# Stick-breaking attention summed by parts, its kept shares left in the scores' bank

## The chip, the cores and the metric

One core of one Trainium2 chip. The metric is the time of one execution of the kernel on the device, in microseconds, as the median of several runs. The core has a matrix engine (TensorE, "PE"; its weight loads are listed as "PEld"), VectorE ("DVE"), ScalarE ("ACT"), GpSimd ("POOL") and SyncE ("SP", which starts the transfers). Each works through its own queue in order; semaphores connect them.

## What is computed

Two layers on 1024 positions of width 1024, in fp32. The first has windowed attention and a gated delta rule, then a feed-forward block; nothing of it changes. The second projects its input to eleven groups of columns, mixes three branches (pooling, convolution, stick-breaking attention) and merges them through gates. The part around the change is the third branch, with 8 heads of 64 columns:

```python
def stick_breaking_attention(q, k, v):
    ...
    def block(args):
        qi, i = args
        logits = jnp.einsum('bqhd,bkhd->bhqk', qi.astype(jnp.float32), kf) * scale
        q_pos = i * Q_BLOCK + jnp.arange(Q_BLOCK)
        mask = key_pos[None, :] < q_pos[:, None]
        log_keep = jnp.where(mask, jax.nn.log_sigmoid(-logits), 0.0)
        later = lax.cumsum(log_keep, axis=3, reverse=True) - log_keep
        weights = jnp.where(mask, jnp.exp(jax.nn.log_sigmoid(logits) + later), 0.0)
        return jnp.einsum('bhqk,bkhd->bqhd', weights, vf)
```

With s = sigmoid(logit), the weight of key k for a query is s(k) times the product of 1 - s(j) over the later keys j before the query. If B(k) is the product of 1 - s(j) from k up to the query, the weight is B(k+1) - B(k).

## The kernel before

The work is written as named steps, one function per step and engine. A planner (`settle`) goes through all steps with a cost per instruction (`Rehearsal`) and a rank per step, and sorts each engine's queue: of the steps that could start next it takes the one that could start first, then the one of lower rank. The resulting orders are fixed in the program. Matrix products of the projections have rank 9 and stand where nothing else can start. `SHIFT` moves the rank of single steps.

The second layer begins with 16 column tiles of projections that are taken whole (`mm`, `mp`; lines 633 to 637 for all projections), then 24 pairs of tiles in a form with seven products for eight (`gp`; lines 861 to 865). The tiles come as `sk` 0, `sq` 0, `sk` 1, `sq` 1, `sv` 0, `sv` 1, `sk` 2, `sq` 2, `sv` 2, `sk` 3, `sq` 3, `sv` 3, `sg` 0 to 3; `sq`, `sk`, `sv` i are queries, keys and values of the pair i of heads, and `sg` the branch's gate. Each tile has two halves; after the first four products, two banks (0 and 1) rotate, and a bank is free again when VectorE's evacuation `evd` has copied it out. The evacuation of `sq` and `sk` of pair 2 and 3 overwrites the buffers of pair 0 and 1 and waits for that pair's last block.

The attention runs by pairs i of heads (a = 0, 1), query blocks qb = 0 to 7 and pieces of at most 512 keys: one piece for the blocks 0 to 3, two for the others, from the right to the left, 12 pieces a pair, 48 in all. The steps of a piece are:

- `sl` (PE, lines 916 to 930): the scores of both heads into banks 2 and 4 or 3 and 5, in turns by the piece's number; on the diagonal block a product with a mask adds -1e30 from the query on.
- `sg` (ACT, lines 1313 to 1326): per head, the sigmoid of the scores into `odds` (line 1321), and from that 1 - odds into `keep` (line 1326, counted by the semaphore as a second part). `odds` has room for two pieces, `keep` for two blocks.
- `ss` (DVE, line 1946): the running product of `keep` from the right, in place, started from the piece on its right.
- `sw` (POOL, line 2179): `odds` times the `keep` of the next key; these are the weights.
- `st` (PE, line 940) and `stc` (ACT, line 1000, which is the line of all copies of that engine): two key blocks of both heads are transposed into bank 6 and copied out. Bank 6 is the only one for transposes ("tr").
- `sv` (PE, line 958): weights times values, summed over the keys into bank 7; `so` (DVE, line 1954) copies a block's result into `yS`, and `s_out` (SP) stores a pair.

The values of a pair are transposed once (`vt`, line 670, and `vc`) from a staging buffer into which `evd` (line 1704) has put them; no `st` of a pair stands before its `vt`. The `gp` of the first tiles use banks 2 to 7 and wait until the attention has left them (`two_bank_free`). GpSimd also makes the low halves of the weights (`wlo`, `vl`; line 2063 for all of that kind).

## Time and profile before

| | us |
|---|---|
| median of 3 runs | 2292.34 |
| lowest and highest | 2290.48, 2293.79 |
| profiled execution | 2289.84 |
| its span, first to last instruction | 2288.0 |
| PE busy in it | 2228.6 (97%) |
| DVE, POOL, ACT busy | 1525.7, 1213.5, 1083.4 |
| mean granted TensorE clock | 0.991 |

The profile lists what each engine did and what ended the idle time before an instruction (its releaser). The granted clock is a share of the full one: 1.00 is 2.4 GHz and 0.50 is 1.2 GHz, the two levels that there are. Matmuls overlap, so the durations of single ones add up to more than the time that they take.

### The profile page before, as it was taken

The numbers are of one execution on the slowest core, as the hardware profiler recorded it, in microseconds if no ns is written. First come the engines' busy times: TensorE is split into PE (matmuls) and PEld (weight loads), VectorE is DVE, ScalarE is ACT, GpSimd is POOL, SyncE is SP. The second block draws the span as 40 slices with busy tenths as digits, with TensorE's granted clock in tenths as the row PEclk, the third lists the DMA queues.
The fourth block names the chain that finished last, engine by engine and source line by source line (L and its number), as shares of the span: only waits on it lengthen the run. The fifth ranks groups of instructions, "written<-read, shape, count | busy, mean of one in ns | idle before, by whom it ended". The sixth has DMA issues, their size and how long they took to land.

```text
span 2288.0 us, 31164 instructions
## 1 busy us (share of the span) xinstructions
PE 2228.6 (97%) x11281; PEld 1769.6 (77%) x11281; DVE 1525.7 (67%) x1961; ACT 1083.4 (47%) x1966; POOL 1213.5 (53%) x792
## 2 busy tenths in 40 slices
PE   9999989999999999999999989998999999999999
PEld 6778867677878888888887756676778888888886
DVE  7865768776597554689439966566686575545745
ACT  5554157675364555444446366554222342225653
POOL 2212145444257666657767355544457795556663
PEclk9999999999999999999999999998999999999999
DMA  4113353344325443855452300011311543348554
GB/s 160 38 45 99 120 179 109 98 127 168 111 89 193 159 153 135 308 172 166 150 170 83 120 19 29 28 47 51 111 65 56 183 153 125 111 136 291 184 171 147
DMA packets 153764, 289.43 MB, mean 126 GB/s; under 512 B 34915, under 2 KB 44387, under 8 KB 153612
## 3 DMA queue, kind: packets, MB, share of 16 engines
q1 hardware_dynamic: 153612, 287.44, 38.0%
q8 instruction: 90, 1.47, 0.3%
q14 instruction: 62, 0.51, 0.1%
HBM read 207.88 MB, written 79.51 MB: 126 GB/s over the span
## 4 chain that ended last, share of the span: by engine, by line
PE 87%; DVE 5%; ACT 3%; POOL 2%; issue 2%; DMA 1%; SPq 0%; DVEq 0%; POOLq 0%; ACTq 0%
PE bank L861 15%; PE bank L865 15%; PE bank L863 15%; PE bank L633 10%; PE bank L637 10%; PE bank L635 10%; PE bank L710 2%; ACT t L1000 2%; PE bank L940 2%; PE bank L927 2%; PE bank L958 1%; POOL t L2063 1%; PE bank L830 1%; POOL t L2179 1%; PE bank L848 1%
## 5 line engine op out<-in xcount | busy, mean ns | idle before, releaser
L2063 POOL TENSOR_TENSOR t<-t,t 128x512 fp32r<-128x512 f32 (+1 forms) x539 | 861.8, 1610 | 805.9 <-ACT t L1000 787.0
L1000 ACT ACTIVATE t<-t 128x512 fp32r<-128x512 f32 (+2 forms) x734 | 468.8, 662 | 754.1 <-PE bank L865 351.3
L861 PE MATMUL bank<-t,t 128*128 128x512 f32 x1568 | 614.5, 392 | 5.4 <-DVE t L1797 4.6
L865 PE MATMUL bank<-t,t 128*128 128x512 f32 x1568 | 611.1, 390 | 0.9 <-DVE t L1425 0.9
L863 PE MATMUL bank<-t,t 128*128 128x512 f32 x1568 | 611.2, 390 | 0.0
L633 PE MATMUL bank<-t,t 128*128 128x512 f32 x1072 | 431.0, 402 | 0.2 <-ACT t L1000 0.2
L637 PE MATMUL bank<-t,t 128*128 128x512 f32 x1072 | 418.9, 391 | 1.3 <-DVE t L1425 0.7
L635 PE MATMUL bank<-t,t 128*128 128x512 f32 x1072 | 418.1, 390 | 1.5 <-POOL t L2063 1.5
L861 PEld LDWEIGHTS bank<-t,t 128*128 128x128 f32 x1568 | 295.0, 188 | 68.6 <-DVE t L1797 5.0
L865 PEld LDWEIGHTS bank<-t,t 128*128 128x128 f32 x1568 | 295.0, 188 | 63.4 <-DVE t L1425 1.7
L863 PEld LDWEIGHTS bank<-t,t 128*128 128x128 f32 x1568 | 295.1, 188 | 62.4 <-issue 1.0
L1000 ACT ACTIVATE t<-bank 128x512 f32<-128x512 f32 (+3 forms) x264 | 148.8, 580 | 249.5 <-PE bank L940 86.6
L1425 DVE TENSOR_TENSOR t<-t,t 128x512 fp32r<-128x512 f32 x192 | 192.5, 1022 | 76.9 <-ACT t L1000 76.2
L633 PEld LDWEIGHTS bank<-t,t 128*128 128x128 f32 x1072 | 201.6, 188 | 49.9 <-issue 10.3
L637 PEld LDWEIGHTS bank<-t,t 128*128 128x128 f32 x1072 | 201.3, 188 | 46.8 <-DVE t L1425 1.5
L635 PEld LDWEIGHTS bank<-t,t 128*128 128x128 f32 x1072 | 201.7, 188 | 44.2 <-issue 3.2
L2013 DVE TENSOR_TENSOR t<-t,bank 128x512 f32<-128x512 f32 x168 | 112.3, 682 | 143.9 <-PE bank L865 143.3
L2179 POOL TENSOR_TENSOR t<-t,t 128x512 f32<-128x512 f32 (+4 forms) x96 | 111.5, 1179 | 104.1 <-DVE t L1946 104.1
L1946 DVE TENSOR_TENSOR_SCAN t<-t,t 128x512 f32<-128x512 f32 (+3 forms) x96 | 123.9, 1315 | 62.1 <-ACT t L1326 61.7
L1416 DVE TENSOR_TENSOR t<-t,t 128x512 f32<-128x512 f32 x55 | 73.2, 1331 | 27.6 <-ACT t L1373 16.4
L1443 DVE SCALAR_TENSOR_TENSOR t<-t,t,t 128x1024 f32<-128x1024 f32 x48 | 76.3, 1593 | 14.2 <-ACT t L1000 12.9
L1713 DVE TENSOR_TENSOR t<-t,bank 128x512 f32<-128x512 f32 x48 | 32.9, 686 | 62.5 <-PE bank L637 61.1
(244 smaller groups left out, 2532.4 us busy)
## 6 DMA issues: line engine op xcount, KB each, us to landing
t<-in_w SPq DMA_DIRECT2D x87, 512.0 KB, 3.5
hid_scr<-t SPq DMA_DIRECT2D x112, 256.0 KB, 2.1
t<-hid_scr SPq DMA_DIRECT2D x112, 256.0 KB, 2.7
t<-in_wf SPq DMA_DIRECT2D x80, 256.0 KB, 3.2
t<-in_wf SPq DMA_DIRECT2D x36, 512.0 KB, 4.1
g_scr<-t SPq DMA_DIRECT2D x36, 512.0 KB, 2.9
t<-g_scr SPq DMA_DIRECT2D x72, 256.0 KB, 3.5
t<-in_wo SPq DMA_DIRECT2D x24, 512.0 KB, 3.6
```

The lines of the kernel that those rows point to most:

```text
L633: e.matmul(ps[:, :], hi[:, w, :], XH[:, x, hs], start=k == 0, stop=False)
L635: e.matmul(ps[:, :], lo[:, w, :], XH[:, x, hs], start=False, stop=False)
L637: last = e.matmul(ps[:, :], hi[:, w, :], XL[:, x, hs], start=False, stop=k == j.nk - 1)
L861: e.matmul(ps, hi, XH, start=start, stop=False)
L863: e.matmul(ps, lo, XH, start=False, stop=False)
L865: return e.matmul(ps, hi, XL, start=False, stop=stop)
L1000: return e.activation(out, in_, ACT.Copy, **kw)
L1425: return tt(out, x, high.bitcast(F32), ALU.subtract)
L1946: e.tensor_tensor_scan(x, x, one_c.broadcast_to([128, k1 - k0]), start, ALU.mult, ALU.mult).then_inc(*tick("ss", a, i, p_))
L2013: tt(out, old, banks[TWO_BANKS[(7 * i + n) % 6]][:, :], ALU.add).then_inc(*tick("qd", i, x))
L2063: return e.tensor_tensor(out, x, high.bitcast(F32), ALU.subtract)
L2179: e.tensor_tensor(odds, odds, M.keep[a][qb % 2][:, k0 + 1:k0 + 1 + n], ALU.mult).then_inc(*tick("sw", a, i, p_))
```

## The change

The attention's sum is written by parts: with B(k) as above and v(-1) = 0, a query's result is the sum over k up to the query of B(k) (v(k-1) - v(k)), plus the query's own v. The weights themselves are no longer formed.

- `sg` is one instruction: it writes sigmoid(-score) back into the scores' bank. The mask adds +1e30 (`farq`), so that masked shares are 0.
- `ss` scans that bank from the right into `keep`: state = share x state + z. For the block's own piece z is the buffer `zr`, with a 1 at the query's own key, and the start is 0; for the other pieces z is 0 and the start is the value on the right. It waits for the transposes (`st`) of two blocks before.
- `sw` and `odds` are gone. `st` transposes `keep` itself and waits for `ss`; the next but one `sl`, and the first four `gp`, wait for `ss` in place of the sigmoids.
- `sv`'s evacuation goes to `yS`, where the values stay, and from the third pair on waits for the store of the pair two before. `vd` (GpSimd) makes the differences of neighbouring values from there, and `vt` transposes these. `so` adds the sum to the values in `yS`.
- `zr` (DVE) fills the buffer of zeros and ones once. The staging buffers no longer have a place for `sv`, so the other tiles' places move.

The diff, without the lists of step names and semaphores:

```diff
--- before.py
+++ after.py
@@ -433,7 +433,7 @@
         self.u3 = self.q1
 
         self.pairs = [dict(q=at(145 + 12 * i, [128, S]), k=at(149 + 12 * i, [128, S]), v=at(153 + 12 * i, [128, 8, 128])) for i in range(2)]
-        self.odds, self.keep = many(169, 4, 2, [128, 2, 512]), [many(177 + 8 * a, 4, 2, [128, S]) for a in range(2)]
+        self.vd, self.zr, self.keep = at(169, [128, S]), at(173, [128, 512]), [many(177 + 8 * a, 4, 2, [128, S]) for a in range(2)]
         self.wT, self.yS = many(193, 2, 4, half), [at(201, [128, S]), at(120.25, [128, S])]
         self.padded = many(108, 4.0625, 3, [128, S + 16])
         self.stage = [x[:, 16:16 + S] for x in self.padded]
@@ -601,7 +601,7 @@
 
         seen = o + rest
         self.whole = o
-        self.stg = {k: n for n, k in enumerate([k for k in seen if k[0] not in ("sq", "sk")])}
+        self.stg = {k: n for n, k in enumerate([k for k in seen if k[0] not in ("sq", "sk", "sv")])}
 
     def evacuations(self, b):
         return [("ev", b)] if self.jobs[b].kind == "o" else [("evd", b)]
@@ -904,8 +904,8 @@
 
     def vt(i, g):
         ps = tr_bank("vt", i, g)
-        q.wait_ge(*[done("evd", B.at["sv", i, f]) for f in range(2)])
-        transposes(ps, M.stage[B.stg["sv", i] % 3], g).then_inc(*tick("vt", i, g))
+        q.wait_ge(done("vd", i))
+        transposes(ps, M.vd, g).then_inc(*tick("vt", i, g))
 
     def pm(g, f):
         last = [b for b in range(B.last["P4"] + 1) if B.jobs[b].bank == f][-1]
@@ -918,7 +918,7 @@
         n, set_, P = 12 * i + p_, p_ % 2, M.pairs[i % 2]
         q.wait_ge(*[done(*x) for x in K.first_use("sl", i, p_)])
         if n >= 2:
-            q.wait_ge(*[part("sg", (a, *K.piece_before(n, 2)), 1) for a in range(2)])
+            q.wait_ge(*[done("ss", a, *K.piece_before(n, 2)) for a in range(2)])
         q.wait_ge(*[done("evd", B.at[k, i, f]) for k in ("sq", "sk") for f in range(2)])
         q.wait_ge(done("mask"), done("evd", B.at["sk", 1, 0]))
         own = k1 == 128 * (qb + 1)
@@ -933,11 +933,11 @@
     def st(i, qb, g):
         p_ = K.piece_of(qb, g)
         ps = tr_bank("st", i, qb, g)
-        q.wait_ge(done("sw", 0, i, p_), done("sw", 1, i, p_))
+        q.wait_ge(done("ss", 0, i, p_), done("ss", 1, i, p_))
         for a in range(2):
             for n in range(min(2, qb + 1 - 2 * g)):
-                o, k = 256 * a + 128 * n, 128 * (2 * g + n) - PIECES[p_][1]
-                last = e.transpose(ps[:, o:o + 128], M.odds[a][:, p_ % 2, k:k + 128], ident)
+                o, k = 256 * a + 128 * n, 128 * (2 * g + n)
+                last = e.transpose(ps[:, o:o + 128], M.keep[a][qb % 2][:, k:k + 128], ident)
         last.then_inc(*tick("st", i, qb, g))
 
     def sv(i, p_):
@@ -1303,7 +1303,7 @@
     def mask():
         q.wait_ge(done("c1"), done("gn", 1, 7))
         copy(M.mask[0][:, :], C("ident"))
-        copy(M.mask[1][:, :], C("negq")).then_inc(*tick("mask"))
+        copy(M.mask[1][:, :], C("farq")).then_inc(*tick("mask"))
 
     def vc(i, g):
         q.wait_ge(done("vt", i, g))
@@ -1313,17 +1313,9 @@
     def sg(a, i, p_):
 
         qb, k0, k1 = PIECES[p_]
-        n, odds = 12 * i + p_, M.odds[a][:, p_ % 2, 0:k1 - k0]
+        z = banks[2 + 2 * a + p_ % 2][:, 0:k1 - k0]
         q.wait_ge(done("sl", i, p_))
-        if n >= 2:
-            i0, p0 = K.piece_before(n, 2)
-            q.wait_ge(*[done("st", i0, PIECES[p0][0], g) for g in K.groups(p0)])
-        e.activation(odds, banks[2 + 2 * a + p_ % 2][:, 0:k1 - k0], ACT.Sigmoid).then_inc(*tick("sg", a, i, p_))
-        q.wait_ge(part("sg", (a, i, p_), 1))
-        if i or qb >= 2:
-            i0, qb0 = (i, qb - 2) if qb >= 2 else (i - 1, qb + 6)
-            q.wait_ge(*[done("sw", a, i0, p0) for p0, piece in enumerate(PIECES) if piece[0] == qb0])
-        e.activation(M.keep[a][qb % 2][:, k0:k1], odds, ACT.Identity, scale=-1.0, bias=one_c).then_inc(*tick("sg", a, i, p_))
+        e.activation(z, z, ACT.Sigmoid, scale=-1.0).then_inc(*tick("sg", a, i, p_))
 
     def stc(i, qb, g):
         x = K.stick.index((i, qb, g))
@@ -1698,7 +1690,13 @@
             else:
                 q.wait_ge(done("fb", 6, 15))
             ts(M.pairs[j.arg % 2][j.kind[1]][:, c], ps[:, :], 0.125 if j.kind == "sq" else 1.0, None, ALU.mult).then_inc(*tick("evd", b))
-        elif j.kind in ("sv", "sg", "pg", "cg"):
+        elif j.kind == "sv":
+            if j.arg >= 2:
+                q.wait_ge(done("s_out", j.arg - 2))
+            else:
+                q.wait_ge(*[done(*x) for x in (K.p3_out if j.arg else K.p3_end)])
+            e.tensor_copy(M.yS[j.arg % 2][:, c], ps[:, :]).then_inc(*tick("evd", b))
+        elif j.kind in ("sg", "pg", "cg"):
             n = B.stg[j.kind, j.arg]
             q.wait_ge(*[done(*x) for x in K.stage_freed(n)])
             e.tensor_copy(M.stage[n % 3][:, c], ps[:, :]).then_inc(*tick("evd", b))
@@ -1938,20 +1936,30 @@
 
         qb, k0, k1 = PIECES[p_]
         keep = M.keep[a][qb % 2]
-        q.wait_ge(done("sg", a, i, p_))
+        q.wait_ge(done("sg", a, i, p_), done("zr"))
         if k1 < 128 * (qb + 1):
             q.wait_ge(done("ss", a, i, p_ - 1))
-        x = keep[:, k0:k1][:, ::-1]
-        start = keep[:, k1:k1 + 1] if k1 < 128 * (qb + 1) else 1.0
-        e.tensor_tensor_scan(x, x, one_c.broadcast_to([128, k1 - k0]), start, ALU.mult, ALU.mult).then_inc(*tick("ss", a, i, p_))
+        if i or qb >= 2:
+            i0, qb0 = (i, qb - 2) if qb >= 2 else (i - 1, qb + 6)
+            q.wait_ge(*[done("st", i0, qb0, g) for g in range(qb0 // 2 + 1)])
+        own = k1 == 128 * (qb + 1)
+        x = banks[2 + 2 * a + p_ % 2][:, 0:k1 - k0][:, ::-1]
+        z = M.zr[:, 512 - (k1 - k0):512][:, ::-1] if own else M.zr[:, 0:1].broadcast_to([128, k1 - k0])
+        start = 0.0 if own else keep[:, k1:k1 + 1]
+        e.tensor_tensor_scan(keep[:, k0:k1][:, ::-1], x, z, start, ALU.mult, ALU.add).then_inc(*tick("ss", a, i, p_))
+
+    def zr():
+
+        q.wait_ge(*[done(*x) for x in K.p3_end])
+        q.wait_ge(done("c1"))
+        e.memset(M.zr[:, 0:384], 0.0)
+        e.tensor_copy(M.zr[:, 384:512], ident).then_inc(*tick("zr"))
 
     def so(i, qb):
         q.wait_ge(done("sv", i, K.piece_of(qb, 0)))
-        if i >= 2:
-            q.wait_ge(done("s_out", i - 2))
-        else:
-            q.wait_ge(*[done(*x) for x in (K.p3_out if i else K.p3_end)])
-        e.tensor_copy(M.yS[i % 2][:, 128 * qb:128 * qb + 128], banks[7][:, 0:128]).then_inc(*tick("so", i, qb))
+        q.wait_ge(*[done("evd", B.at["sv", i, f]) for f in range(2)])
+        y = M.yS[i % 2][:, 128 * qb:128 * qb + 128]
+        tt(y, banks[7][:, 0:128], y, ALU.add).then_inc(*tick("so", i, qb))
 
 
 
...
@@ -2170,15 +2178,17 @@
         q.wait_ge(done("cz", i), *[done(*x) for x in K.two_done("gb", i)])
         e.tensor_tensor(M.yC[i][:, :], M.yC[i][:, :], M.stage[B.stg["gb", i] % 3], ALU.mult).then_inc(*tick("yg", i))
 
-    def sw(a, i, p_):
-
-        qb, k0, k1 = PIECES[p_]
-        n = min(k1, 128 * qb + 127) - k0
-        odds = M.odds[a][:, p_ % 2, 0:n]
-        q.wait_ge(done("ss", a, i, p_))
-        e.tensor_tensor(odds, odds, M.keep[a][qb % 2][:, k0 + 1:k0 + 1 + n], ALU.mult).then_inc(*tick("sw", a, i, p_))
-
-    return dict(zx=zx, yg=yg, sw=sw, wlo=wlo, lm=lm, tex=tex, sc=sc, ap=ap, zlo=zlo, vl=vl, ft1=ft1, ft4=ft4, fg=fg, hacp=hacp, bm1p=bm1p, blp=blp, ml=ml, ofp=ofp)
+    def vd(i):
+
+        y = M.yS[i % 2]
+        q.wait_ge(*[done("evd", B.at["sv", i, f]) for f in range(2)])
+        q.wait_ge(done("zr"))
+        if i:
+            q.wait_ge(done("vt", i - 1, 0), done("vt", i - 1, 1))
+        e.tensor_tensor(M.vd[:, 0:1], M.zr[:, 0:1], y[:, 0:1], ALU.subtract)
+        e.tensor_tensor(M.vd[:, 1:S], y[:, 0:S - 1], y[:, 1:S], ALU.subtract).then_inc(*tick("vd", i))
+
+    return dict(zx=zx, yg=yg, vd=vd, wlo=wlo, lm=lm, tex=tex, sc=sc, ap=ap, zlo=zlo, vl=vl, ft1=ft1, ft4=ft4, fg=fg, hacp=hacp, bm1p=bm1p, blp=blp, ml=ml, ofp=ofp)
 
 
 def sync_engine(e, q, K):
@@ -2552,7 +2562,7 @@
     def two_bank_free(self, n):
         if n >= 6:
             return self.two_read(n - 6)
-        return [("sg", a, 3, p) for a in range(2) for p in (10, 11)] if n < 4 else [("stc", 3, 7, g) for g in range(4)] + [("vc", 3, 1)] if n == 4 else [("so", 3, 7)]
+        return [("ss", a, 3, p) for a in range(2) for p in (10, 11)] if n < 4 else [("stc", 3, 7, g) for g in range(4)] + [("vc", 3, 1)] if n == 4 else [("so", 3, 7)]
 
     def two_place(self, c, k):
 
@@ -2780,7 +2790,7 @@
         if n < 3:
             return self.p3_out
         kind, i = self.stage_keys[n - 3]
-        return [{"cx": ("cz", i), "gc": ("zx", i), "gb": ("yg", i), "pv": ("pf", i), "sv": ("vc", i, 1)}.get(kind, ("g_out", kind, i))]
+        return [{"cx": ("cz", i), "gc": ("zx", i), "gb": ("yg", i), "pv": ("pf", i)}.get(kind, ("g_out", kind, i))]
 
     def branch_at(self, h, x):
         return 12 * h + ((8, 9, 10, 11, 0, 1, 2, 3, 4, 5, 6, 7).index(x) if h == 0 else x)
...
@@ -3113,6 +3123,7 @@
 
     B, add = K.bulk, p.add
     add("act", "mask")
+    add("dve", "zr", rank=4)
     add("sp", "plw")
     for k in range(3):
         add("dve", "wz", k, rank=6)
@@ -3146,6 +3157,7 @@
         for x in range(7):
             add("dve", "qd", i, x, rank=1)
     for i in range(4):
+        add("pool", "vd", i, rank=3)
         for g in range(2):
             add("pe", "vt", i, g, rank=5, ring="tr", frees=[("vc", (i, g))], behind=[("st", (i - 2, 7, 1))] if i >= 2 else ())
             add("act", "vc", i, g, rank=4)
@@ -3154,7 +3166,6 @@
             for a in range(2):
                 add("act", "sg", a, i, p_, rank=4)
                 add("dve", "ss", a, i, p_, rank=4)
-                add("pool", "sw", a, i, p_, rank=4)
             for g in K.groups(p_):
                 add("pe", "st", i, qb, g, rank=4, ring="tr", frees=[("stc", (i, qb, g))], behind=[("vt", (i, 0)), ("vt", (i, 1))])
                 add("act", "stc", i, qb, g, rank=3)
@@ -3298,7 +3309,7 @@
     c["tri1"] = (s >= t).astype(f)
     c["neg0"] = np.where(t >= s, 0, NEG).astype(f)
     c["neg1"] = np.where(t <= s, 0, NEG).astype(f)
-    c["negq"] = np.where(t < s, 0, NEG).astype(f)
+    c["farq"] = np.where(t < s, 0, -NEG).astype(f)
     c["own32"] = (s // 32 == t // 32).astype(f)
     q = np.arange(32)[None, :]
     for b in LEVELS[:TOP]:
```

## Rows read from the trace of the kernel before

**Rows 1.** the page's first part: busy time, share of the span, instructions of PE
```profile
PE 2228.6 (97%) x11281; PEld 1769.6 (77%) x11281; DVE 1525.7 (67%) x1961; ACT 1083.4 (47%) x1966; POOL 1213.5 (53%) x792
```

**Rows 2.** busy us (instructions) by engine, then PEclk, DMA share, GB/s, in four stretches
```profile
1278.00:1340.00 62.00, 61.78 (x322) 47.52 (x321) 51.76 (x65) 26.96 (x52) 23.59 (x16) 1.00 0.31 102
1340.00:1380.00 40.00, 32.92 (x234) 20.26 (x233) 24.79 (x25) 26.49 (x51) 22.74 (x21) 0.91 0.08 27
1380.00:1560.00 180.00, 178.79 (x1128) 126.87 (x1128) 113.59 (x125) 101.42 (x193) 89.26 (x68) 1.00 0.09 30
1560.00:1600.00 40.00, 31.61 (x175) 24.63 (x175) 23.10 (x23) 15.15 (x27) 21.89 (x15) 0.83 0.22 73
```

**Rows 3.** the same view of the two stretches at the lower clock
```profile
1354.50:1360.50 6.00, 5.81 (x28) 3.32 (x30) 3.44 (x4) 5.19 (x10) 2.07 (x2) 0.50 0.01 1
1570.80:1582.00 11.20, 8.41 (x47) 6.11 (x48) 6.85 (x7) 7.63 (x13) 7.92 (x7) 0.50 0.00 0
```

**Rows 4.** timeline at the projections' end: start, us, engine, line, operation [idle before <-releaser]
```profile
1547.15 0.62 ACT L1326 ACTIVATE t<-t,t 128x384 f32<-128x384 f32 x1
...
1566.05 4.11 DVE L1946 TENSOR_TENSOR_SCAN t<-t,t 128x384 f32<-128x384 f32 x2
...
1570.87 1.12 PE L940 MATMUL bank<-t,t 128*128 128x128 f32 x4 [5.67 <-POOL t L2179]
...
1581.78 2.15 DVE L1946 TENSOR_TENSOR_SCAN t<-t,t 128x512 f32<-128x512 f32 x1
1581.85 0.78 PE L861 MATMUL bank<-t,t 128*128 128x512 f32 x1
```

**Rows 5.** PE's waits: waiting line <- releaser, us in total, times, longest
```profile
PE bank L940 <- POOL t L2179: 8.1, 7, 5.7
...
PE bank L940 <- ACT t L1000: 4.3, 7, 0.7
```

**Rows 6.** groups by line, 1260 to 1610: busy us, mean ns | idle before
```profile
L2179 POOL TENSOR_TENSOR t<-t,t 128x512 f32<-128x512 f32 (+4 forms) x96 | 111.5, 1179 | 104.1 <-DVE t L1946 104.1
...
L1326 ACT ACTIVATE t<-t,t 128x512 f32<-128x512 f32 (+3 forms) x96 | 59.2, 616 | 3.1
...
L1000 ACT ACTIVATE t<-bank 128x512 f32<-128x512 f32 (+1 forms) x90 | 50.0, 555 | 98.0 <-PE bank L940 86.6 <-PE bank L670 6.8 <-PE bank L865 4.4
...
L1321 ACT ACTIVATE t<-bank 128x512 f32<-128x512 f32 (+3 forms) x96 | 45.9, 478 | 3.2 <-PE bank L940 2.5 <-PE bank L930 0.7
...
L1704 DVE COPY t<-bank 128x512 f32<-128x512 f32 x16 | 10.9, 684 | 19.0 <-PE bank L637 19.0
```

**Rows 7.** timeline of the stretch without products, one piece of 512 for head 0
```profile
1352.03 0.63 PE L940 MATMUL bank<-t,t 128*128 128x128 f32 x4 [0.78 <-POOL t L2179]
...
1353.34 0.66 PE L940 MATMUL bank<-t,t 128*128 128x128 f32 x4 [0.69 <-ACT t L1000]
...
1354.53 0.59 ACT L1321 ACTIVATE t<-bank 128x512 f32<-128x512 f32 x1
...
1355.15 0.72 ACT L1326 ACTIVATE t<-t,t 128x512 f32<-128x512 f32 x1
...
1355.91 1.28 DVE L1946 TENSOR_TENSOR_SCAN t<-t,t 128x512 f32<-128x512 f32 x1 [3.21 <-ACT t L1326]
...
1357.27 1.09 POOL L2179 TENSOR_TENSOR t<-t,t 128x512 f32<-128x512 f32 x1 [3.10 <-DVE t L1946]
```

**Rows 8.** VectorE's scan by form; the scan, a bank's sum by source: ns min/median/max
```profile
L1946 DVE TENSOR_TENSOR_SCAN t<-t,t 128x512 f32<-128x512 f32 x48 | 72.6, 1527 | 45.7 <-ACT t L1326 45.7
...
L1946 DVE TENSOR_TENSOR_SCAN t<-t,t x96: 393/1283/2799, 1282.2 to 1581.8; 128x512 f32<-128x512 f32 x48, 128x128 f32<-128x128 f32 x16, 128x256 f32<-128x256 f32 x16, 128x384 f32<-128x384 f32 x16
...
L2013 DVE TENSOR_TENSOR t<-t,bank x168: 670/682/690, 1588.4 to 2053.7; 128x512 f32<-128x512 f32 x168
```

**Rows 9.** timeline at the value transposes of pair 0
```profile
1309.38 2.94 POOL L2063 TENSOR_TENSOR t<-t,t 128x1024 fp32r<-128x1024 f32 x1 [7.93 <-ACT t L1000]
...
1310.03 0.60 PE L670 MATMUL bank<-t,t 128*128 128x128 f32 x4
```

More of the change, by code:

```diff
@@ L2869, in signals @@
     return g
[L2872 removed]
+PARTS = dict(mp=0, fsq=2, wc=2, nr=2, kr=2, gb=5, ebx=2, gr=2, fr=2, qx=2, na=2, nc=2, gq=2, cv=4, gc=5, gd=2, lmul=2, sol=2, lex=2, zi=2, ge=2, kk_in=4, gS=2, inv_out=4, inv_in=2, as1=2, as2=2, cz=3, pf=2)
 PARTS["or"] = 2
```

3 lines of the change are left out of this document (1 added, 2 removed), and 4 rows, old and new, of the table SIGNALS.

## The prediction

> **What bounds the kernel now.** I read the page's engine totals first. TensorE (PE) is busy 2228.6 of 2288.0 us, 97% [rows 1], so the kernel cannot gain from work that moves off another engine; it gains only where PE stands still or runs at its lower clock. Then I cut the span into stages by engine. The change touches the stretch from the first scores at 1278 us to 1600 us, so I read that one in four pieces [rows 2]. From 1278 to 1340 and from 1380 to 1560 PE is busy 61.78 of 62 and 178.79 of 180 us at the full clock: the attention runs in the shadow of the projections' products there, and whatever the change saves is worth nothing. In the other two pieces it is not hidden. From 1340 to 1380 PE is busy 32.92 of 40 us at a mean clock of 0.91; from 1560 to 1600 it is busy 31.61 of 40 us at 0.83. The reader is to see that the whole prize lies there: idle time is 322 - 305.1 = 16.9 us. The clock adds to it: two stretches ran at 0.50, the lower of the two levels, with PE busy 5.81 and 8.41 us in them [rows 3]; half of that work's time, 2.9 + 4.2 = 7.1 us, would not have been needed at the full clock. The ceiling is 24.0 us, about 1%.
>
> Why are those two stretches bare? From 1340 on no product can be started, since the evacuation of `sk` of pair 2 waits for the last block of pair 0 and only two banks rotate: PE has the attention alone. The second stretch is the end of the projections: PE has been idle for 5.67 us at 1570.87, so the last product ended at 1565.2, and the branch products (`gp`) begin at 1581.85 [rows 4], with the last two blocks of pair 3 in between. Next I read PE's own waits. Of transposes (`st`), 8.1 us wait for GpSimd's product of shares and 4.3 us for ScalarE's copy out of the one transpose bank [rows 5]. So about half of the idle time ends with an instruction that the change takes away.
>
> **What is removed.** Per head and piece, 96 times: ScalarE's `1 - odds` (59.2 us in all, mean 616 ns) and GpSimd's product (111.5 us, mean 1179 ns) [rows 6]. On the chain from scores to transpose that is one 0.72 and one 1.09 us step for a piece of 512, and head 1's sigmoid no longer stands behind head 0's second activation: 0.72 + 0.72 + 1.09 = 2.5 us, plus the hand-overs, out of a chain that is now sigmoid 0.59, complement 0.72, sigmoid 0.59, complement 0.72, scan 1.28, product 1.09, or 5.0 us [rows 7]. The buffers `odds` go too; with them goes the rule that a sigmoid waits for the transposes of two pieces before. In its place the scan waits for the transposes of two blocks before, which is further back.
>
> **What is added, in the shadow.** `zr` is a memset and a copy of 128 columns on VectorE, at most 0.8 us (the shortest scan, 128 columns, takes 393 ns [rows 8]), before 1340, where PE's products cover it; uncovered it would cost those 0.8 us once. `so` becomes a sum instead of a copy, with the same bank read: over 512 columns a copy out of a bank takes 684 ns on the mean [rows 6] and a sum with a bank operand 682 as the median [rows 8], so nothing is added. The next block's sums wait for it as before. The evacuation of `sv` writes another buffer and nothing else. Its new wait, for the store of pair i - 2, comes behind the evacuation of `sk`, which already waits for that pair's last block, and two tiles' products lie between: nothing; behind it on VectorE would stand the scans, and the two rotating banks would stop. `vd` is new on GpSimd, four times two instructions; the nearest row is a 1024-column operation there, 2.94 us [rows 9]. It delays the value transposes (`vt`) of pair 0, which began at 1310.03, and with them the first `st`, by 3 to 4 us, and pushes the low halves of the weights behind it by as much. PE has products of `sv` 1 and `sk` 2 to do then, so I take nothing; if that cover is gone it is 3 us once, for pair 0. No DMA is added or removed, so SP's queue keeps its entries; stage buffers shift by one place without a new wait.
>
> **What is added, on the path.** The scan now reads the scores' bank. The trace has no scan from a bank. The nearest row is the same scan from SBUF: 512 columns at a mean of 1527 ns [rows 8], 1.28 at its undisturbed best [rows 7]; all widths run from 393 to 2799 ns [rows 8]. A VectorE sum with one operand in a bank takes 670 to 690 ns over 168 instances [rows 8], so a bank by itself does not slow the engine. I take 1.53, unchanged, with 1.28 below and 2.8 above. The sigmoid in place in the bank: 478 ns on the mean as now [rows 6], with 555 (the copies out of banks in the same rows) above and 0.1 less below; it is off the bound. On the scan's slowness the trace and a page can be weighed. The Trainium skill, SBUF — State Buffer, section "Who interferes with whom", says that a VectorE instruction with two SBUF inputs contends with a GpSimd instruction that reads SBUF, and one with a single SBUF input does not. The steady 670 to 690 ns above agree. By that rule the 48 scans of 512 would lose 48 x (1.527 - 1.28) = 12 us of VectorE time, and each chain 0.25 us more; by the row alone nothing.
>
> The bank is held longer: the next but one scores (`sl`) wait for both scans, not for both sigmoids. From the end of `sl` that was 0.59 + 0.72 + 0.59 = 1.9 us; it becomes 0.59 + 2 x 1.53 = 3.7 us. The first four `gp` wait likewise for the last scans. In the trace the last scan (2.15 us from 1581.78) ended at 1583.93, 2.1 us after the first `gp` product [rows 4]; with the shorter chain before it I count 1 us lost there.
>
> **The sum.** In the bare stretch at 1340 the loss is 7.1 + 2.9 = 10.0 us. The waits for GpSimd go (0.78 us in the row shown), and the chain no longer limits how far the scores run ahead. What stays are gaps of 0.69 us for the copy out of the single transpose bank [rows 7]; in all, PE's waits of this kind before `st` come to 4.3 us [rows 5]. I let 4 us stay and count 6 back, the clock included, since PE stood still less before it fell. In the stretch at 1560 the loss is 8.4 + 4.2 = 12.6 us. Its core is one wait of 5.67 us. The scan that it waited for had its input from 1547.77 on (1547.15 + 0.62) and ran at 1566.05, because VectorE's queue had the operands' sums and the last evacuations in front of it [rows 4]. By the plan's costs, I take it, the complement made that scan come later than it did; without it, and with scores that need no transpose first, the attention also gets further within the products. I count 8 back and leave 4.6. Then 1 us for the bank at the start of `gp`, and 2 us for waits in a new order that I cannot place, since the planner sorts every queue anew from here on. In all 6 + 8 - 1 - 2 = 11 us. The profiled execution has 2289.84 us around its span of 2288.0 and would become 2278.8; the median 2292.34 is 2.5 us above that execution, and I forecast **2281.3**.
>
> **Rivals.** (a) *The transpose bank is the limit.* `st`, its copy and the next `st` go through one bank, and the removed steps ran beside this ring. For it: the 0.69 us gaps. Against: 8.1 us of waits name GpSimd. Then only the 0.78 us at 1352 and some 3 of the 5.67 us at 1570 return: 4 us, **2288**. (b) *The held bank stops PE: slower.* PE's queue is in order, so an `sl` that waits for a late scan stands before the products. The added hold is 1.8 us a piece (3.7 - 1.9). It decides once two pieces of scores are wanted within less than the hold and its hand-overs, some 4 us. For it: VectorE waits in its queue for evacuations, and a scan 18 us late has been seen [rows 4]. Against: 48 pieces in the 304 us from 1278 to 1582 are 6.3 us apart, two of them 12.7. If a third of the pieces, 16, lose it, that is 29 us, beside 11 gained: **2310**; with 10 of them 2299. The Trainium skill's PSUM — Partial Sum Buffer page, section "Summary: rules for kernel authors", asks to evacuate a bank promptly, which speaks for this rival; the row of the hold is what prices it. (c) *The change doesn't do what it says*: a scan from a bank runs at its upper end, 2.8 us. The 48 scans of 512 alone then cost 48 x 1.27 = 61 us more on VectorE, which is already busy 24.79 + 23.10 of the 80 us of the bare stretches [rows 2] and 213 of the 322; the bare stretches grow by a third of it, 20 us: **2310**.
>
> **How the numbers follow.** The forecast has a chance of 0.60, (a) 0.20, (b) 0.13, (c) 0.04, and 0.03 is left for orders that I cannot see. The forecast's own range is 2274 to 2289: 18 us back, or 3. Its top and much of (a) lie beyond the border of 0.2% (4.6 us, about what a measurement of this kernel can tell from no change), at 2287.8. Faster: 0.58 of the forecast and 0.08 of (a), 0.66. Same: 0.02 of the forecast, 0.12 of (a), 0.01 of (b) and the 0.03 left, 0.18. Slower: 0.12 of (b) and (c), 0.16. The range goes from 2271, where all but 3 us of the ceiling returns, to 2296, which takes in (a) and the mild end of (b).
>
> **What would show it.** Right: the stretches at 0.50 clock are gone or shorter, the wait of 5.67 us is gone, `st` waits for VectorE and not for GpSimd, scans of 512 lie at 1.28 to 1.53 us. `gp` begins within 6 us of the last projection product. Wrong: PE idle ahead of `sl` (L927) with scans as releaser would be (b); gaps of 0.69 us before `st` in the same number and a stretch as long as before would be (a); scans over 2 us with GpSimd at rest, (c). A stall of several us in a place that is now full would say that the new order, not the chain, made the time.

## The result and the profile after

| | before | after |
|---|---|---|
| median, us | 2293.07 | 2265.72 |
| lowest and highest | 2290.48, 2293.83 | 2264.57, 2267.36 |
| profiled execution, its span | 2289.84, 2288.0 | 2266.77, 2265.0 |

The ratio is 0.9882, 95% interval 0.9869 to 0.9894: 27 us faster by the medians, 23 by the two profiled executions. The forecast was 2281.3 with a range from 2271 to 2296. The direction was right; the time lies 5 us below the range, and the gain is more than twice the one forecast.

The page's line of engine totals for the kernel after answers to [rows 1]:

```profile
PE 2218.3 (98%) x11281; PEld 1767.4 (78%) x11281; DVE 1487.2 (66%) x1963; ACT 1030.3 (45%) x1870; POOL 1109.4 (49%) x704
```

PE runs as many matmuls as before. The four stretches of [rows 2] in the kernel after (length; busy us and instructions of PE, PEld, DVE, ACT, POOL; granted clock, DMA share, GB/s):

```profile
1278.00:1340.00 62.00, 61.99 (x324) 48.01 (x324) 52.77 (x71) 21.90 (x39) 18.75 (x10) 1.00 0.35 111
1340.00:1380.00 40.00, 40.00 (x298) 27.30 (x296) 21.68 (x30) 20.48 (x42) 2.38 (x1) 1.00 0.08 28
1380.00:1560.00 180.00, 180.00 (x1189) 131.58 (x1186) 94.27 (x126) 70.87 (x136) 22.41 (x13) 1.00 0.11 38
1560.00:1600.00 40.00, 38.42 (x168) 31.27 (x167) 25.97 (x30) 11.45 (x20) 22.78 (x16) 1.00 0.26 88
```

Both bare stretches are full but for 1.6 us. Idle time from 1278 to 1600 fell from 16.9 us to 322 - 320.41 = 1.6, and the low clock, which had cost 7.1 us, is gone there. Together that is 15.3 + 7.1 = 22.4 us. That it is so near the 23.0 us that the span lost is in part chance: in the profiled execution after, the first score product started at 1281.51 us instead of 1278.34, so it was 3.2 us behind before the changed part began (in the profiled executions of the experiments that start lies anywhere from 1278.05 to 1282.30), and from the first scores to the end it gained 1009.7 - 983.5 = 26.2 us, nearly the 27 of the medians. The 4 us beyond idle time and clock lie in PE's own busy time; what they consist of is not shown.

PE's waits from 1278 to 1610 in the kernel after answer to [rows 5] (waiting line <- releaser: total, times, longest). This is the whole list:

```profile
PE bank L863 <- POOL t L2071: 0.9, 1, 0.9
PE bank L861 <- ACT t L1000: 0.7, 1, 0.7
```

No wait before scores, transposes or values is left, not even those for the copy out of the single transpose bank. What PE does in that time is seen in the line groups of 1340 to 1380: the projections' products (one of the three matmul lines), before:

```profile
L633 PE MATMUL bank<-t,t 128*128 128x512 f32 x4 | 1.7, 418 | 0.0
```

and after:

```profile
L633 PE MATMUL bank<-t,t 128*128 128x512 f32 x16 | 6.8, 426 | 0.0
```

Sixteen instead of four products of this line stand in the stretch. The evacuation of `sk` of pair 2, which waits for the last block of pair 0, shows why. Timeline of VectorE before:

```profile
1374.88 1.29 DVE L1700 TENSOR_SCALAR t<-bank 128x512 f32<-128x512 f32 x2
```

and after:

```profile
1365.36 1.29 DVE L1692 TENSOR_SCALAR t<-bank 128x512 f32<-128x512 f32 x2
```

The attention of pair 0 ends 9.5 us earlier, so the banks come free earlier; and some products now stand in the stretch before that, as the timeline of PE after shows:

```profile
1353.85 0.47 PE L633 MATMUL bank<-t,t 128*128 128x512 f32 x1
```

The same holds at the end. The last value products by source, before and after (ns min/median/max, first and last start; the window begins at 1500):

```profile
L958 PE MATMUL bank<-t,t x160: 272/273/475, 1501.9 to 1594.0; 128*64 128x128 f32 x160
```

```profile
L958 PE MATMUL bank<-t,t x144: 272/273/323, 1500.5 to 1538.8; 128*64 128x128 f32 x144
```

Before, the attention ended 29 us after the last product of the projections (1565.2, [rows 4]); now it ends some 22 us ahead of it, and the first `gp` product, at 1581.85 before [rows 4], is at 1561.81:

```profile
1561.81 0.49 PE L861 MATMUL bank<-t,t 128*128 128x512 f32 x1 [0.72 <-ACT t L1000]
...
1563.17 0.50 PE L863 MATMUL bank<-t,t 128*128 128x512 f32 x1 [0.86 <-POOL t L2071]
```

The scan from the bank, by form (busy us, mean ns), answers to [rows 8]:

```profile
L1949 DVE TENSOR_TENSOR_SCAN t<-bank,t,t 128x512 f32<-128x512 f32 x32 | 39.7, 1273 | 16.9 <-ACT bank L1318 16.9
L1949 DVE TENSOR_TENSOR_SCAN t<-bank,t 128x512 f32<-128x512 f32 x16 | 19.1, 1212 | 1.7 <-PE bank L940 1.1
```

### The profile page after: what moved, and what is told of

It reads as the page before. It is cut to its first block, busy times and chain, and to the rows that moved or that the text cites. A ratio compares the mean times of both kernels' runs of the same rounds, so it can differ in the third digit from the quotient of the medians.

```text
span 2265.0 us, 30924 instructions
## 1 busy us (share of the span) xinstructions
PE 2218.3 (98%) x11281; PEld 1767.4 (78%) x11281; DVE 1487.2 (66%) x1963; ACT 1030.3 (45%) x1870; POOL 1109.4 (49%) x704
## 4 chain that ended last, share of the span: by engine, by line
PE 87%; DVE 6%; ACT 2%; issue 2%; DMA 2%; POOL 1%; SPq 0%; DVEq 0%; POOLq 0%; ACTq 0%
PE bank L865 14%; PE bank L861 14%; PE bank L863 14%; PE bank L633 10%; PE bank L637 10%; PE bank L635 10%; PE bank L710 2%; PE bank L927 2%; PE bank L958 2%; PE bank L940 2%; ACT t L1000 1%; DVE t L1417 1%; PE bank L830 1%; PE bank L665 1%; PE bank L848 1%
## 5 line engine op out<-in xcount | busy, mean ns | idle before, releaser
L1949 DVE TENSOR_TENSOR_SCAN t<-bank,t 128x128 f32<-128x128 f32 (+3 forms) x64 | 49.9, 807 | 26.3 <-PE bank L940 22.2
L2090 POOL TENSOR_TENSOR t<-t,t 128x512 f32<-128x512 f32 x32 | 43.6, 1370 | 46.1 <-DVE t L1528 16.4
```

## The experiments

The result said where the time went, not which part of the change sent it there. The theories at the outset: (A) the steps removed from the chain, GpSimd's product above all and ScalarE's complement; (B) the rule that a sigmoid waits for the transposes of two pieces before, because `odds` has two places; (C) the memory that the scan reads, and who holds the bank; (D) the planner's new order. Later: (L) a closed ring out of product, complement and that rule (the steps of a piece wait for one another, and its sigmoid for the transposes of two pieces before), against (S) separate prices that add up and (M) only the longest counts. Unless said otherwise an experiment is the kernel after with something put back. Each has its ratio to the kernel before with the 95% interval; "above after" is its ratio less 0.9882, times 2293 us, and good to about 3 us. The diffs are shortened to the lines that matter; waits, semaphore counts and buffers that follow from them are left out.

### One part put back at a time

**GpSimd's product** (A), of the kept shares with themselves, after each scan:

```diff
+    def sw(a, i, p_):
+        ...
+        e.tensor_tensor(M.spare[:, 0:k1 - k0], x, x, ALU.mult)
     def st(i, qb, g):
-        q.wait_ge(done("ss", 0, i, p_), done("ss", 1, i, p_))
+        q.wait_ge(done("sw", 0, i, p_), done("sw", 1, i, p_))
```

> The changed kernel with a GpSimd product put back between scan and transposes: per head and piece it multiplies the kept shares with themselves into a spare buffer that nobody reads, and the transposes wait for it, as they waited for the weights before. The chain gets back 1.1 us per piece of 512, and GpSimd 96 instructions. If the length of the chain made the gain (theory A: what left the chain between scan and transposes was the wait for GpSimd), 8 to 15 of the 27 us go and the time is 2274 to 2281 us. If the gain lies in scores and scans that no longer wait for transposes (theory B: the odds' two buffers are gone, so the scores run ahead and PE always has another step), at most 4 us go: 2265 to 2270.

Measured: 2269.01, 0.9898 (0.9883 to 0.9913), 3.7 us above after, as B expected. Put back alone, the product whose wait had half of PE's idle time to its name [rows 5] takes a seventh of the gain.

**ScalarE's complement** (A):

```diff
-        e.activation(z, z, ACT.Sigmoid, scale=-1.0)
+        e.activation(z, z, ACT.Sigmoid)
+        e.activation(z, z, ACT.Identity, scale=-1.0, bias=one_c)
```

> The changed kernel with the complement put back as a second ScalarE instruction, in place in the scores' bank: sigmoid, then 1 - x, then the scan. 96 instructions of 0.4 to 0.72 us are back on ScalarE and on the chain, and the bank is held 0.7 us longer per head. Theory A (length of the chain): 5 to 8 us go, 2271 to 2274. Theory B (scores and scans that no longer wait for transposes): at most 3, 2265 to 2269.

Measured: 2273.45, 0.9919 (0.9903 to 0.9936), 8.5 us above after, as A expected: the dearest part when put back alone, and a third of the gain. The complement also makes the hold of the bank longer here.

**The sigmoid's wait** (B):

```diff
         q.wait_ge(done("sl", i, p_))
+        if n >= 2:
+            i0, p0 = K.piece_before(n, 2)
+            q.wait_ge(*[done("st", i0, PIECES[p0][0], g) for g in K.groups(p0)])
         e.activation(z, z, ACT.Sigmoid, scale=-1.0)
```

> The changed kernel with one wait of the kernel before put back: a sigmoid waits until the transposes of two pieces before are done, as it did when the odds had room for two pieces. No instruction is added. Theory B (the scores and scans no longer wait for transposes, so that PE always has another step between two transposes and their copy): most of the gain goes, 2280 to 2290 us, with gaps of 0.69 us before transposes and an idle stretch without products as before the change. If the gain comes from shorter work on the other engines (A), at most 5 us go: 2265 to 2271.

Measured: 2271.8, 0.9905 (0.9891 to 0.992), 5.3 us above after: far from what B expected and just above A's band. With the rule back and both steps gone, 22 of the 27 us stay.

**The scan in SBUF** (C): the sigmoid writes `keep`, the scan works there in place, the bank is free after the sigmoid.

```diff
-        e.activation(z, z, ACT.Sigmoid, scale=-1.0)
+        e.activation(M.keep[a][qb % 2][:, k0:k1], z, ACT.Sigmoid, scale=-1.0)
-        e.tensor_tensor_scan(keep[:, k0:k1][:, ::-1], x, z, start, ALU.mult, ALU.add)
+        e.tensor_tensor_scan(x, x, z, start, ALU.mult, ALU.add)
```

> Summed by parts, but not from the bank: the one sigmoid writes the kept shares into their SBUF buffer, the scan works in place there, and the bank is free after the sigmoid, as before the change. The sigmoid waits for the transposes of two blocks before. Theory A and B: the same gain as the change within 3 us, 2263 to 2269. Theory C (the scan from the bank is what gains, since it no longer slows down beside GpSimd: 1.27 us in place of 1.53 for 512): scans of 512 go back to 1.4 to 1.55 us on the mean and 5 to 12 us of the gain go, 2271 to 2278.

Measured: 2269.0, 0.9901 (0.9887 to 0.9916), 4.4 us above after, at the upper end of what A and B expected, with scans of 512 at 1372 ns on the mean.

**The bank alone, on the kernel before** (C from the other side): the complement goes to the bank and the scan reads it there; `odds`, product and wait stay.

```diff
-        e.activation(M.keep[a][qb % 2][:, k0:k1], odds, ACT.Identity, scale=-1.0, bias=one_c)
+        e.activation(banks[2 + 2 * a + p_ % 2][:, 0:k1 - k0], odds, ACT.Identity, scale=-1.0, bias=one_c)
```

> The kernel before with the bank part alone: the complement is written into the scores' bank and the scan reads it there; odds, GpSimd's product and its waits stay, and the next but one scores wait for the scans. Theory A and B: no gain, or a loss by the longer hold of the bank, 2290 to 2300. Theory C (the undisturbed scan): 5 to 12 us of gain, 2281 to 2288.

Measured: 2293.68, 1.0005 (0.9995 to 1.0014): no gain. Its scans of 512 took 1280 ns (32 of them) and 1219 (the 16 of a block's own piece), but the held bank shows, as the waits of PE from 1278 to 1610 tell:

```profile
PE bank L940 <- ACT t L1000: 8.0, 10, 1.3
PE bank L927 <- DVE t L1946: 4.6, 3, 3.4
```

The second line is rival (b) of the prediction at work: scores that wait for scans, 4.6 us.

**The planner** (D). In the kernel after, the planner is told that the hand-overs on the chain are as long as the removed steps were; and in the kernel before that product and complement cost nothing.

```diff
+ more = 1554 if (k[0], x[0]) == ("ss", "st") else 900 if (k[0], x[0]) == ("sg", "ss") else 0
- when[x] = max(when.get(x, 0.0), ends[k])
+ when[x] = max(when.get(x, 0.0), ends[k] + more)
```

> The changed kernel's instructions, sorted by a planner that is told the chain is as long as before: it takes the scan to be ready 0.9 us later after the sigmoid and the transposes 1.55 us later after the scan (its costs of the complement and of GpSimd's product). Nothing is longer on the chip. Theory D (the gain is the queues' new order: the attention is placed ahead of the last products): half of the gain or more goes, 2278 to 2288, with a tail after the last product. Theory B: the scores still run ahead, at most 5 us go, 2265 to 2271.

Measured: 2268.53, 0.9892 (0.9877 to 0.9906), 2.3 us above after, where D expected half of the gain to go.

```diff
- clock[q] = t + r.ns
+ clock[q] = t + (0 if k[0] == "sw" else r.ns)
```

> The kernel before, its instructions unchanged, sorted by a planner that takes the complement and GpSimd's product to cost nothing. Theory D: the order alone gains, 2275 to 2284 us, and the attention ends before the last product. Theory B: no gain, 2288 to 2298, since the sigmoids still wait for transposes; the stretch without products stays bare.

Measured: 2315.16, 1.0094 (1.0077 to 1.011), 22 us slower than before, which neither theory expected. PE's waits from 1278 to 1620:

```profile
PE bank L940 <- POOL t L2179: 31.8, 19, 2.6
```

An order made for a short chain is harmful as long as the chain is long: `st` then stands too early in PE's queue. So the order isn't the gain, but a wrong one has a price as large. D falls.

### Parts put back together

**Product and complement:** both edits at once.

> The changed kernel with both steps put back on the chain, GpSimd's product into a spare buffer (cost 3 us alone) and the complement in the bank (cost 8 alone). The chain is as long as before the change, and what stays of the change is that scores and scans wait for no transposes of two pieces before. Theory B: the costs add, 2273 to 2279, with no tail after the last product, so at least half of the gain stays. Theory A: the gain is gone, 2285 to 2295.

Measured: 2276.97, 0.9929 (0.9914 to 0.9944), 10.8 us above after; 3.7 + 8.5 = 12.2. They add up.

**Product and the sigmoid's wait:**

> The kernel after with GpSimd's product of 512 columns and the sigmoid's wait for the transposes of two pieces before put back; no complement. The output is the whole output. Theory S: 2265.7 + 3 + 6 = 2275 us. Theory L: the ring is closed but without the complement's two steps of 0.72 us: between the sum and 2283 us. Theory M: 2272 us.

Measured: 2291.06, 0.9987 (0.9978 to 0.9996), 24 us above after, where the two alone come to 3.7 + 5.3 = 9. All three theories expected less, 2275 (S), up to 2283 (L) and 2272 (M); S and M fall, S by 15 us. Both bare stretches are back (PE alone: busy, clock, DMA):

```profile
1340.00:1380.00 40.00, 32.48 (x260) 1.00 0.08 27
...
1540.00:1600.00 60.00, 49.77 (x283) 0.86 0.15 49
```

Its timeline shows the ring, from the sigmoid of a piece to that of the next but one:

```profile
1357.69 1.08 ACT L1323 ACTIVATE bank<-bank 128x512 f32<-128x512 f32 x2
...
1358.32 2.46 DVE L1954 TENSOR_TENSOR_SCAN t<-bank,t,t 128x512 f32<-128x512 f32 x2 [3.52 <-ACT bank L1323]
...
1359.68 2.22 POOL L2203 TENSOR_TENSOR t<-t 128x512 f32<-128x512 f32 x2 [3.71 <-DVE t L1954]
...
1362.69 0.66 PE L941 MATMUL bank<-t,t 128*128 128x128 f32 x4
...
1364.04 0.66 PE L941 MATMUL bank<-t,t 128*128 128x128 f32 x4
...
1365.23 0.59 ACT L1323 ACTIVATE bank<-bank 128x512 f32<-128x512 f32 x1
```

First scan 0.63 us after the sigmoid's start, both scans done at 1360.78, the product at 1361.90, the two groups of transposes at 1364.70, behind a product of values and one copy of the transpose bank, and only then, behind that copy on ScalarE, the next sigmoid: 7.54 us for two pieces. Between the same two pieces (block 6 and block 7, keys 0 to 511, pair 0) lie 9.29 us in the kernel before (1354.53 and 1363.82), part of it at the lower clock, and 5.52 in the kernel after (1345.97 and 1351.49). There PE is never idle in between, and works on scores, transposes and values alone: some 5.5 us is what PE itself needs for two such pieces. In the 7.54 us of the ring, which no product fills either, it is busy for 5.92.

**Complement and the sigmoid's wait:**

> The kernel after with ScalarE's complement and the sigmoid's wait for the transposes of two pieces before put back; no product on GpSimd. The output is the whole output. Theory S: 2265.7 + 8 + 6 = 2280 us. Theory L: the ring is closed but without the 1.1 us of the product: 2280 to 2287 us. Theory M: 2274 us.

Measured: 2279.25, 0.9939 (0.9926 to 0.9953), 13 us above after; 8.5 + 5.3 = 13.8. These two add up, as S has it; L's band, 2280 to 2287, begins less than the error above it.

**All three, and all three with the scan in SBUF:**

> The kernel after with all three ties put back at once: ScalarE's complement (in place in the bank), GpSimd's product of 512 columns between scan and transposes (of the kept shares with themselves, into a buffer that nobody reads), and the rule that a piece's sigmoid waits for the transposes of two pieces before. The output is the whole output. Alone they cost 8, 3 and 6 us; the first two together cost 11. Theory L (a closed loop: with all three, scores, sigmoid, complement, scan, product and transposes of every second piece form one ring, whose length sets the attention's pace; each tie alone leaves slack in the ring): more than the sum, 2286 to 2293 us, the last values' product (sv) ends at 1580 us or later, and PE is bare again at the end: under 54 of the 60 us from 1540 to 1600. Theory S (each instruction costs its own share, wherever it stands): the plain sum, 2265.7 + 11 + 6 = 2283 us, the last sv at about 1565, 57 of the 60 us from 1540 to 1600. Theory M (only the longest of them counts): no more than the first two together, 2277 us.

> As the first kernel of this set (complement, product and the sigmoid's wait all put back), and the complement goes to the buffer of kept shares, where the scan works in place as in the kernel before; the bank is free when the complement is written. The output is the whole output. What is left of the change is then only that the sum is made by parts with one difference per pair (vd) and the scan adds instead of multiplying. If the ring and its instructions are the whole of the change: 2289 to 2295 us, the time before. If something else in the change (the transposes read the kept shares, the operand of zeros and one 1, the evacuation of sv) is worth more than 4 us, it stays below 2287. Scans of 512 beside GpSimd: 1.4 to 1.55 us on the mean, since two SBUF operands are read again.

Measured: 2303.66, 1.0045 (1.0033 to 1.0058), 37 us above after, twice the sum of 17.5 and more than L expected; and 2297.48, 1.0023 (1.0013 to 1.0033), 5 us above the kernel before and 2.5 above the band expected. The second has everything of the kernel before but the weights themselves. Its waits of PE from 1278 to 1610 are nearly those of [rows 5]:

```profile
PE bank L941 <- POOL t L2205: 9.2, 4, 5.6
PE bank L941 <- ACT t L1001: 5.5, 8, 0.7
```

So the sum by parts, its `vd`, the changed scan and the other evacuation have brought nothing of their own: the whole gain is the three ties and the bank.

The same runs can be read from the other end, from all three ties (2303.66). Without the product 24 us come back (2279.25), without the sigmoid's wait 27 (2276.97), without the complement 13 (2291.06). So product and wait are worth some 25 us each where the other ties stand, and 4 and 5 where they don't: what a tie is worth depends on whether the others close the ring.

### What the ring is made of

Product and wait cost 15 us more together than apart. Either the ring does it, by its length and its depth (the pieces that may be under way in it), or the product's place behind the low halves of the weights on GpSimd's queue.

**A short product in the same place**, with the wait:

```diff
- e.tensor_tensor(M.spare[:, 0:k1 - k0], x, x, ALU.mult)
+ e.tensor_tensor(M.spare[:, 0:32], x[:, 0:32], x[:, 0:32], ALU.mult)
```

> Product and sigmoid's wait put back as in the run of 2291 us, but GpSimd's product works on 32 columns only, in the same place of its queue, so that it is some 0.8 us shorter for a piece of 512 (0.40 us was the product of 128 columns, 1.05 that of 512). The output is the whole output. If the place in the queue (the low halves of 2.4 us before it) makes the 16 us that go beyond the sum of the two alone: 2285 us or more. If the length of the ring makes it: 2273 to 2279 us, near the plain sum of 2275.

Measured: 2276.04, 0.9924 (0.9909 to 0.9939), 9.6 us above after, near the plain sum of 9. The place in the queue doesn't do it; the length does.

**A deeper ring with the full product:**

```diff
- if n >= 2:
-     i0, p0 = K.piece_before(n, 2)
+ if n >= 3:
+     i0, p0 = K.piece_before(n, 3)
```

> Product of 512 columns and sigmoid's wait put back, but the sigmoid waits for the transposes of three pieces before instead of two. The output is the whole output. If the ring of two pieces is what the two form together: 2268 to 2273 us, near the kernel with the product alone (2269). If each of the waits costs wherever it stands, or the product in GpSimd's queue does, ring or not: 2283 us or more.

Measured: 2269.4, 0.9898 (0.9882 to 0.9915), 3.7 us above after, as with the product alone. One piece more of depth takes away 20 us, and PE's waits of transposes for the copy, 6.2 us with two pieces, are gone.

**A third buffer in the kernel before.** All its instructions stay: complement, product, scan in SBUF.

```diff
+ self.odds = [[at(4.875 + 2 * a, half), odds[a][:, 0, :], odds[a][:, 1, :]] for a in range(2)]
- n, odds = 12 * i + p_, M.odds[a][:, p_ % 2, 0:k1 - k0]
+ n, odds = 12 * i + p_, M.odds[a][p_ % 3 if i < 3 else 1 + p_ % 2][:, 0:k1 - k0]
- if n >= 2:
-     i0, p0 = K.piece_before(n, 2)
+ back = 3 if i < 3 else 2
+ if n >= back:
+     i0, p0 = K.piece_before(n, back)
- behind=[("vt", (i, 0)), ("vt", (i, 1))])
+ behind=[("vt", (i, 0)), ("vt", (i, 1))] + [("st", K.stick[x - 1]) for x in [K.stick.index((i, qb, g))] if x])
```

The last line makes the planner keep the transposes in the order of the blocks. In its order for the kernel before they stand so already, but for the first two.

> The kernel before with a third buffer of shares (odds) for pairs 0 to 2, so that a sigmoid waits for the transposes of three pieces before instead of two; pair 3 keeps two, since no memory is free for it there. Complement, product and scan in SBUF stay, and transposes are kept in the order of the blocks. The output is the whole output. If the ring of two pieces is what the kernel before lost: 2275 to 2283 us, PE busy 34 us or more of 1340 to 1380 (32.9 before), the last values' product before 1575 us. If complement and product cost by their own lengths wherever they stand, the time stays: 2288 us or more.

Measured: 2270.84, 0.9911 (0.9894 to 0.9927): three quarters of the gain, 20 of 27 us, without the sum by parts, and more than the 2275 to 2283 expected. The two stretches (PE, PEld, DVE, ACT, POOL, clock, DMA) and PE's longest wait from 1278 to 1600:

```profile
1340.00:1380.00 40.00, 39.29 (x285) 27.84 (x283) 26.00 (x30) 26.83 (x53) 22.07 (x19) 1.00 0.07 27
...
1560.00:1600.00 40.00, 38.00 (x160) 30.79 (x159) 22.12 (x26) 10.12 (x17) 18.87 (x15) 0.96 0.34 118
```

```profile
PE bank L960 <- DVE t L1957: 1.6, 1, 1.6
```

GpSimd and ScalarE are as busy as in [rows 2] (164 and 175 us of the 322, against 157 and 170), and no score, transpose or value product waits for them; only `gp`'s operands do, 1.3 and 0.7 us.

Each variant is sorted anew by the planner, so every number holds an order too. The two planner runs bound that only in part: 2.3 us one way, 22 the other, where the planner was told something untrue. What the remaining 6.6 us between the third buffer and the kernel after consist of (product, complement, scan in SBUF, pair 3 with two places) wasn't taken apart. Where the 15 us of product and wait together lie, the profiled executions do show. PE's busy time with the product alone:

```profile
1340.00:1380.00 40.00, 37.04 (x290) 1.00 0.08 28
...
1540.00:1600.00 60.00, 58.42 (x269) 1.00 0.26 84
```

and with the sigmoid's wait alone:

```profile
1340.00:1380.00 40.00, 36.73 (x289) 1.00 0.08 27
...
1540.00:1600.00 60.00, 58.42 (x298) 1.00 0.25 84
```

From 1340 to 1380 the losses nearly add up: 3.0 and 3.3 us alone, 7.5 with both (32.48, above). In the tail each alone costs nothing against the kernel after, and both leave 49.77 us at a mean clock of 0.86: 8.6 us more of idle time, and some 6 us by the low clock, half of the 12.0 us that PE is busy from 1560 to 1576.5 at 0.50. The last value products with product and wait, and with complement and wait (the window begins at 1520):

```profile
L959 PE MATMUL bank<-t,t x132: 272/273/477, 1526.7 to 1595.0; 128*64 128x128 f32 x132
```

```profile
L958 PE MATMUL bank<-t,t x132: 272/273/323, 1520.6 to 1565.6; 128*64 128x128 f32 x132
```

So it is in all runs: where the last value product starts by 1571, the projections' products cover the tail, and PE is busy 58.0 us or more of these 60; where it starts at 1594 or later, 46.8 to 52.1. No run lies between. A delay of the attention is cheap in the tail as long as it ends within the products, and dear once it outlasts them. Why the complement costs 13 us once product and wait are in, and 8 with the wait alone, wasn't taken apart; with all three the low clock stands in the stretch from 1340 to 1380 too (0.83).

## Why the prediction went wrong

**Where the prize lies: right.** Of the 22.4 us of idle time and clock, all but 1.4 came from the two stretches named; from 1278 to 1340 and 1380 to 1560 PE gained 0.2 and 1.2 us.

**The additions: right, and none was paid for.** The sigmoid in place takes 478 ns on the mean, the sum in `so` 279 (the copy 273 in the whole trace). The first `st` came at 1325.0 instead of 1314.35, later than the 3 to 4 us allowed for (3.2 of it because the scores began later); PE was busy 61.99 of 62 us meanwhile. The cover that the text named held.

**The scan: taken at 1.53, measured at 1.27 and 1.21,** the lower end. The 48 scans of 512 took 58.8 us instead of 72.6, 13.8 less. The bank alone shows that this isn't owed to the missing product: there GpSimd's product stays, and the scans take 1.28 and 1.22. The Trainium skill's rule (SBUF — State Buffer, "Who interferes with whom") gave 12, so the trace agrees with the rule here, and the row alone, 0, was the worse guide. The scan in SBUF shows what all of C was worth in time, 4.4 us.

**The failed step: what stays in the bare stretches.** "I let 4 us stay and count 6 back" and "I count 8 back and leave 4.6": measured were 0.0 and 1.6. Three things are wrong in it.

1. The 0.69 us gaps [rows 7] were read as the limit of the single transpose bank. They were only the sign that PE had nothing else ready. With scores, values and products at hand PE does these while ScalarE copies, and the 4.3 us [rows 5] became 0.0 with the bank still single. Rival (a), 2288, rested on the same reading.
2. The stretch from 1340 to 1380 was taken as given, "PE has the attention alone". But its end is set by the attention itself, through the evacuation of `sk`. A faster attention doesn't only close gaps: it brings the next products 9.5 us earlier. In the tail likewise: the prediction said that the attention "gets further within the products", and then still left a third of the loss, although an attention that ends before the products leaves no tail at all.
3. The steps on the chain and the rule that a sigmoid waits for the transposes of two pieces before were named as things that go, but no term of the sum has the ring that they form together. The runs show that opening it either way gives most of the gain: 22 us with both steps gone, the scan in the bank and the rule kept (the sigmoid's wait), 20 with the steps kept and a third place in `odds`. [Rows 5] name who came last, GpSimd: its product costs 3.7 us where the rule is gone and 24.1 - 5.3 = 19 where the rule stands.

**The last two terms,** -1 us for banks held at the start of `gp` and -2 for the order, didn't appear either. `gp` waits 0.7 for ScalarE and 0.9 for GpSimd, for operands, since the last scan was long over. The held bank, rival (b) with 0.13, shows as scores that wait for scans: 4.6 us in the bank alone, 4.4 with product and sigmoid's wait, 2.7 with product and complement, and none in the kernel after. The PSUM — Partial Sum Buffer page of the Trainium skill, "Summary: rules for kernel authors", asks for prompt evacuation; in the kernel after the longer hold cost no wait. That the steps behind the bank had become shorter by more than the hold grew would explain it, but no run shows this by itself.

**The range.** It began at 2271, "where all but 3 us of the ceiling returns". With full return (10.0 + 12.6 and the 1.4 us of the other two stretches) the sum would have been 2289.84 - 24.0 = 2265.8 for the profiled execution, against 2266.77 measured. That this fits so well is luck: from the first scores on 26.2 us were gained, and the medians' 27 has an interval from 24.3 to 30.0, so the ceiling itself seems to have been 2 or 3 us too low. It counted idle time and the low clock, and nothing of PE's remaining busy time.

## What to carry to other kernels

Look first for rings: follow a buffer from its writer to the wait that frees it, count the places, and compare the ring's time per piece with the pace at which it must run; one more place can be worth as much as shorter steps (20 and 22 us here), and two cheap ties can be costly together. A tail that is bare because a slow stage outlasts the work that could cover it goes wholly once that stage ends in time, so count all of it, not a share of each gap; the stretch that waited for the evacuation filled by degrees instead (29.6 to 40 of its 40 us in these runs). The engine named by a wait is the last link of the ring, not its price: put that link back alone, and again with the other links in place, before giving it a price.

## What the hardware showed that was not expected

Contention between VectorE and GpSimd runs both ways. The prediction counted only VectorE's loss. Two experiments have the same product on GpSimd beside the scan, once from SBUF (all three with the scan in SBUF), by form:

```profile
L1956 DVE TENSOR_TENSOR_SCAN t<-t,t 128x512 f32<-128x512 f32 x48 | 71.5, 1513 | 53.7 <-ACT t L1328 53.7
...
L2205 POOL TENSOR_TENSOR t<-t 128x512 f32<-128x512 f32 x48 | 66.1, 1377 | 63.1 <-DVE t L1956 60.1 <-POOL t L2205 0.4
```

and once from the bank (all three):

```profile
L1956 DVE TENSOR_TENSOR_SCAN t<-bank,t,t 128x512 f32<-128x512 f32 x32 | 40.5, 1277 | 57.1 <-ACT bank L1325 57.0
...
L1956 DVE TENSOR_TENSOR_SCAN t<-bank,t 128x512 f32<-128x512 f32 x16 | 19.1, 1218 | 9.5 <-ACT bank L1325 9.5
...
L2205 POOL TENSOR_TENSOR t<-t 128x512 f32<-128x512 f32 x48 | 49.9, 1040 | 78.6 <-DVE t L1956 76.4
```

VectorE's scan gets 16 to 19% shorter by reading the bank, and GpSimd's product 24%. A bank as such isn't slower for the scan: 1257 to 1285 ns over the 32 of 512 columns with a start value in the kernel after, against the 1.28 us of [rows 7], a scan of 512 in SBUF while GpSimd was at rest.
